# A recurrent layer's gate products and convolution, redistributed between VectorE, ScalarE and GpSimd

## The edit

The product of the second direction (`gate_u` for direction 1) goes from VectorE to GpSimd (`pool_u`), as the last operation of each pass of GpSimd's loop. The centre tap of the first 768 of 2304 elements goes from ScalarE to VectorE, for tiles 2 to 15. The context's three taps are taken out of `conv_taps` and stand with that centre piece in `conv_ctx`, which VectorE runs between the forward and the backward scan. The centre piece counts on a semaphore that the first layer used before (`r_cx`).

```diff
@@ names
+        CM = 768
+        r_cx, cx_had = v_ex, 8 * NH
@@ GpSimd
+        def pool_u(e, c):
+            i = 2 * c + 1
+            e.wait_ge(r_w, i + 1)
+            e.wait_ge(r_v, i + 1)
+            e.wait_ge(r_u, i)
+            e.tensor_tensor(out=RG[i % 4], in0=RG[i % 4], in1=RT[i % 2], op=ALU.mult).then_inc(r_u, 1)
...
                     pool_gate(e, c - 1)
                 if c + 2 < NCT:
                     cast_x(e, c + 2)
+                if c < NCT:
+                    pool_u(e, c)
@@ ScalarE, act_center
-            e.activation(out=RX[c % 3], in_=XL, func=AF.Identity, scale=cw2, bias=cb).then_inc(r_ct, 1)
+            e.activation(out=RX[c % 3][:, CM:NT], in_=XL[:, CM:NT], func=AF.Identity, scale=cw2, bias=cb).then_inc(r_ct, 1)
@@ VectorE
+        def conv_ctx(e, c):
+            xc = RX[c % 3]
+            if c >= 3:
+                e.wait_ge(r_w, 2 * (c - 3) + 2)
+                if c >= 5:
+                    e.wait_ge(ld_xc, 16 * (c - 4))
+            e.wait_ge(r_xl, c + 1)
+            e.wait_ge(r_ct, c + 1)
+            e.tensor_scalar(out=xc[:, 0:CM], in0=XL[:, 0:CM], scalar1=rgv[:, c, 2:3], scalar2=rgv[:, c, 4:5], op0=ALU.mult,
+                            op1=ALU.add).then_inc(r_cx, 1)
+            for i, (tap, sh) in enumerate(((0, -2), (1, -1), (3, 1))):
+                lo, hi = max(0, -sh), -max(0, sh)
+                if i == 0:
+                    e.wait_ge(r_cx, cx_had + c - 1)
+                else:
+                    e.wait_ge(r_tc, 2 * c + i)
+                mm = e.scalar_tensor_tensor(out=xc[:, lo:256 + hi], in0=XL[:, lo + sh:256 + hi + sh], scalar=rgv[:, c, tap:tap + 1],
+                                            in1=xc[:, lo:256 + hi], op0=ALU.mult, op1=ALU.add)
+                mm.then_inc(r_tc if i < 2 else r_cc, 1)
+
         def conv_taps(e, c):
             xc = RX[c % 3]
             for i, (tap, sh) in enumerate(((0, -2), (1, -1), (3, 1))):
-                cw = rgv[:, c, tap:tap + 1]
                 lo, hi = max(0, -sh), -max(0, sh)
-                if i == 0:
-                    e.wait_ge(r_ct, c + 1)
-                else:
+                if i > 0:
                     e.wait_ge(r_tl, 2 * c + i)
...
-                if i > 0:
-                    e.wait_ge(r_tc, 2 * c + i)
-                mm = e.scalar_tensor_tensor(out=xc[:, lo:256 + hi], in0=XL[:, lo + sh:256 + hi + sh], scalar=cw, in1=xc[:, lo:256 + hi],
-                                            op0=ALU.mult, op1=ALU.add)
-                mm.then_inc(r_tc if i < 2 else r_cc, 1)
...
-        def gate_u(e, c, d):
-            i = 2 * c + d
+        def gate_u(e, c):
+            i = 2 * c
...
             for c in range(NCT + 1):
                 if c > 0:
                     scan_f(e, c - 1)
+                if c + 2 < NCT:
+                    conv_ctx(e, c + 2)
+                if c > 0:
                     scan_b(e, c - 1)
...
                     gate_w(e, c, 1)
-                    for d in range(2):
-                        gate_v(e, c, d)
-                        gate_u(e, c, d)
+                    gate_v(e, c, 0)
+                    gate_u(e, c)
+                    gate_v(e, c, 1)
```

More of the change, by code:

```diff
@@ L1774, in conv_taps @@
             for i, (tap, sh) in enumerate(((0, -2), (1, -1), (3, 1))):
-                cw = rgv[:, c, tap:tap + 1]
                 lo, hi = max(0, -sh), -max(0, sh)
-                if i == 0:
-                    e.wait_ge(r_ct, c + 1)
-                else:
+                if i > 0:
                     e.wait_ge(r_tl, 2 * c + i)
-                mm = e.scalar_tensor_tensor(out=xc[:, 256 + lo:NT + hi], in0=XL[:, 256 + lo + sh:NT + hi + sh], scalar=cw,
-                                            in1=xc[:, 256 + lo:NT + hi], op0=ALU.mult, op1=ALU.add)
+                mm = e.scalar_tensor_tensor(out=xc[:, 256 + lo:NT + hi], in0=XL[:, 256 + lo + sh:NT + hi + sh],
+                                            scalar=rgv[:, c, tap:tap + 1], in1=xc[:, 256 + lo:NT + hi], op0=ALU.mult, op1=ALU.add)
                 mm.then_inc(r_tl if i < 2 else r_cl, 1)
-                if i > 0:
-                    e.wait_ge(r_tc, 2 * c + i)
-                mm = e.scalar_tensor_tensor(out=xc[:, lo:256 + hi], in0=XL[:, lo + sh:256 + hi + sh], scalar=cw, in1=xc[:, lo:256 + hi],
-                                            op0=ALU.mult, op1=ALU.add)
-                mm.then_inc(r_tc if i < 2 else r_cc, 1)
         def conv_head(e, c):
```

## The computation

```python
def _conv_centred(xb, conv_w, conv_b):
    y = lax.conv_general_dilated(xb, conv_w[:, None, :], window_strides=(1,), padding=[(2, 1)], ...)
    return y + conv_b

def rglru_mixer(h_ctx, h_lat, ...):
    def prep(hh):
        xb, g = jnp.split(hh @ w_in, 2, axis=-1)
        return _conv_centred(xb, conv_w, conv_b), g
    def coeffs(xb, d):                     # d: direction, forward 0, backward 1
        r = sigmoid(xb @ w_a[d] + b_a[d]); ig = sigmoid(xb @ w_x[d] + b_x[d])     # blocks of 256
        log_a = -RG_C * r * softplus(-lam[d])
        return exp(log_a), sqrt(-expm1(2.0 * log_a)) * (ig * xb)
    def readout(hsum, g):
        return (hsum * silu(g)) @ w_out
    # context and latents: conv, coeffs, then h[t] = a[t] * h[t-1] + u[t] in both directions;
    # the latents' scans start from the last state of the context's scan of the same direction
    return readout(h_forward + h_backward, g_l)
```

## The kernel as it stood

| | us |
|---|---|
| Time, median of 3 runs | 1833.91 (1833.02 to 1837.85) |
| Span of the profiled execution, slowest core (core 6) | 1837.0 |
| Spans of the 8 cores | 1827.2 to 1837.0 |
| VectorE busy, 1250 to 1350 | 99.16 of 100 |
| ScalarE busy, 1250 to 1350 | 93.58 of 100 |
| TensorE busy, 1250 to 1350 | 77.39 of 100 |
| GpSimd busy, 1250 to 1350 | 33.51 of 100 |
| Forward scans of the layer, first and last start | 1215.9 and 1731.6 (16) |

### Profiler output for the unedited kernel

One profiled execution on the slowest core, in us unless ns is written; L12 is line 12 of the kernel. 1 busy time (PEld: TensorE's weight loads), 2 busy tenths in 40 slices (PEclk: granted clock), 3 DMA queues, 4 the chain that ended last, 5 costly groups with the idle time before them and its releaser, 6 DMA issues.

```text
span 1837.0 us, 35370 instructions; the slowest of 8 cores (1827.2 to 1837.0 us)
## 1 busy us (share of the span) xinstructions
PE 1586.0 (86%) x10464; PEld 852.7 (46%) x10464; DVE 1520.2 (83%) x1956; ACT 1276.3 (69%) x1795; POOL 561.4 (31%) x744
## 2 busy tenths in 40 slices
PE   1799999999999999999988998887777777757987
PEld 0366556666566665566655444333233232322433
DVE  2776887988789888888877765499999999997986
ACT  2766667766678667777765333699999999998522
POOL 1034443445334444443442000032342342332000
PEclk9699999999999999999997998999999999988989
DMA  9522154431346323443238553224334334336256
GB/s 207 128 33 45 32 78 66 74 55 32 62 66 92 41 41 56 60 66 55 37 119 192 161 201 123 29 42 67 47 57 63 48 59 61 48 57 196 65 152 198
DMA packets 161778, 152.15 MB, mean 83 GB/s; under 512 B 100772, under 2 KB 133668, under 8 KB 159798
## 3 DMA queue, kind: packets, MB, share of 16 engines
q0 software_dynamic: 77216, 62.79, 24.6%
q1 hardware_dynamic: 81304, 78.69, 15.0%
q10 hardware_dynamic: 3072, 8.39, 1.5%
HBM read 164.20 MB, written 40.30 MB: 111 GB/s over the span
## 4 chain that ended last, share of the span: by engine, by line
PE 47%; DVE 17%; issue 16%; ACT 14%; POOLq 2%; POOL 2%; DMA 1%; DVEq 1%; ACTq 0%; SPq 0%
PE ps L809 21%; PE ps L732 6%; PE ps L684 5%; DVE arena L1859 4%; PE ps L832 3%; DVE arena L1853 3%; DVE arena L1825 3%; PE ps L1079 2%; ACT arena L1380 2%; ACT arena L1274 2%; ACT arena L1385 2%; POOLq L477 2%; ACT arena L1414 2%; DVE arena L1602 1%; PE ps L847 1%
## 5 line engine op out<-in xcount | busy, mean ns | idle before, releaser
L809 PE MATMUL ps<-arena 128*128 128x512 bf16 (+1 forms) x2560 | 537.0, 360 | 13.9 <-ACT arena L1228 5.4
L809 PEld LDWEIGHTS ps<-arena 128*128 128x128 bf16 x2560 | 241.0, 98 | 245.7 <-issue 32.3
L510 POOL TENSOR_SCALAR arena<-arena,small 128x512 f32<-128x512 f32 (+1 forms) x160 | 201.6, 1263 | 317.4 <-ACT arena L1236 316.5
L1079 PE MATMUL ps<-arena 128*128 128x512 bf16 (+1 forms) x640 | 179.5, 402 | 78.6 <-ACT arena L1380 63.2
L1380 ACT ACTIVATE arena<-ps,rgvh 128x512 f32<-128x512 f32 (+1 forms) x320 | 181.1, 655 | 25.1 <-DVE arena L1825 16.1
L1602 DVE SCALAR_TENSOR_TENSOR arena<-arena,small,ps 128x128 f32<-128x128 f32 x512 | 148.1, 339 | 20.7 <-ACT arena L1274 5.1
L585 POOL TENSOR_TENSOR arena<-arena 128x2048 f32<-128x2048 f32 x14 | 65.9, 4705 | 323.9 <-DVE arena L1835 323.9
L1021 PE MATMUL ps<-arena 128*128 128x512 bf16 (+1 forms) x640 | 132.7, 368 | 28.5 <-DVE arena L1786 25.5
L530 POOL TENSOR_SCALAR arena<-arena,small 128x128 bf16<-128x128 f32 x352 | 126.0, 375 | 99.2 <-DVE arena L1602 51.8
L1236 ACT ACTIVATE arena<-ps 128x512 f32<-128x512 f32 (+1 forms) x160 | 85.5, 554 | 100.4 <-PE ps L809 100.2
L1079 PEld LDWEIGHTS ps<-arena 128*128 128x128 bf16 x640 | 54.1, 104 | 202.9 <-issue 195.1
(11 more groups left out here) (175 smaller groups left out, 3237.8 us busy)
## 6 DMA issues: line engine op xcount, KB each, us to landing
arena<-hgw POOLq DMA_DIRECT2D x32, 512.0 KB, 9.9
arena<-adaw POOLq DMA_DIRECT2D x12, 1024.0 KB, 10.9
arena<-x SPq DMA_DIRECT2D x4, 2048.0 KB, 31.9
arena<-rgw POOLq DMA_DIRECT2D x32, 256.0 KB, 9.4
arena<-x SPq DMA_DIRECT2D x16, 512.0 KB, 6.0
x<-arena SPq DMA_DIRECT2D x16, 512.0 KB, 3.1
arena<-x SPq DMA_DIRECT2D x64, 128.0 KB, 3.7
out<-arena ACTq DMA_DIRECT2D x64, 128.0 KB, 2.4
```

Source lines behind the costliest of these rows:

```text
L510: e.tensor_scalar(out=sv, in0=sv, scalar1=c1v[:, h:h + 1], scalar2=c0v[:, h:h + 1], op0=ALU.mult, op1=ALU.add).then_inc(g_FR, 1)
L809: mm = e.matmul(pj_bank(h, t)[:, 0:sz], lhsT=wq[:, kc, i * 128:(i + 1) * 128], rhs=hT0[:, kc, s0:s0 + sz], start=(kc == 0), stop=(kc == 7))
L1079: mm = e.matmul(PU[u % 3][:, 0:sz], lhsT=axb[hh % 2][:, (axi * 2 + d) * 2 + ic, ao * 128:(ao + 1) * 128], rhs=xcb[hh % 2][:, ic, s0:s0 + s ...
```

## Timing with the edit

Slower: a run takes 2.6% more time than it did.

| | before | after |
|---|---|---|
| Time, median, us | 1833.47 (1832.91 to 1837.85) | 1881.19 (1881.01 to 1884.35) |
| Span of the profiled execution, slowest core, us | 1837.0 (core 6) | 1879.3 (core 5) |
| VectorE, ScalarE, GpSimd busy in 1250 to 1624, us of 374 | 370.54, 353.09, 122.81 | 340.64, 324.19, 214.64 |

The changed kernel is slower by 47.7 us, a ratio of 1.0262 (95% interval 1.0244 to 1.0279).

What follows compares the result with a forecast made beforehand. VectorE paces the recurrent stage; GpSimd's product, waiting for the scan, lengthens its period from 34.2 to 37.0 us. Terms +36, -2.6, -5 and +5 sum to +34, giving 1868 us, range 1853 to 1888.

Steps and rivals of the forecast that it cites:

- The direction: Whole kernel: slower with chance 0.89, same 0.06, faster 0.05.
- the mechanism of the ordinary periods: Recurrent stage: GpSimd's product waits for the forward scan, then delays the backward scan; period 37.0 us, +2.8.
- the last two periods: Last channels, without context work: ScalarE paces them, and the change gives back 5 us there.
- the others: Remaining terms of the sum: +36 us in 13 periods, -2.6 before the first scan, +5 before the last backward scan.
- GpSimd's product and VectorE's scan shut each other out: Between the scans: product waits 4.95 us, then runs 5.2; context's work covers 2.6 and the backward scan waits for the rest.
- The period: Time from one forward scan to the next: 34.2 us before, 37.0 after, +2.8 in 13 periods, +36.
- the context's work brings no gain by itself: Latent taps end 0.6 us sooner but their successor stays tied to GpSimd's 4.55 + 4.10 us; 34.3 us, no gain.
- The two ends: Start and end of the recurrent stage: -2.6 us before the first scan, +5 before the last backward scan.

## Review

### Why the prediction was right, and where one of its terms missed

The prediction said 1868 us with a range of 1853 to 1888; 1881.2 was measured. The direction and the mechanism of the ordinary periods were right. The sum was 13 us short: one term, that of the last two periods, was off by 22 us and had the wrong sign, and the others were 3, 1 and 4 us too large. That the time still lay inside the range is in part luck: the 22 us alone would have made it 1890, and the smaller errors, 8 us the other way, brought it back.

**The main cause: GpSimd's product and VectorE's scan shut each other out.** The prediction held that the product, released when the scan starts, would wait for the scan's 4.95 us, run about 5.2 and keep the backward scan waiting. The trace has the product at 9.50 us and the backward scan waiting 2.27 us for it. With the product held back until the forward scan had ended it took 5.06 us and ended 5.2 us after the scan instead of 4.85, and the kernel was 54.0 us over the kernel before instead of 47.7. So the move took 2.56 us off VectorE and put 4.85 us of GpSimd between the two scans, the second of which needs the product. With the product moved to GpSimd and nothing else changed, VectorE waited 5.03 us between its scans, the period was 34.2 - 2.56 + 5.03 = 36.7 us, and the kernel took 1885.6 us where the one before took 1835.2 beside it. This accounts for 32.9 of the 47.7 us; 15.4 more come at one place near the end, from a weight load that the product delays (below). The Trainium skill, "SBUF — State Buffer", section "Who interferes with whom", says that a VectorE instruction with two SBUF inputs contends with a GpSimd instruction that reads SBUF, that the lock on the ports they share is exclusive, and that the order of issue decides who blocks. The traces agree: the scan kept its 4.95 us and the product waited; and where GpSimd's gate came first, the gate pass of VectorE waited (4.35 us instead of 2.55, with the product back on VectorE). The centre piece and the context's taps, which read PSUM, took 1.05 and 1.67 us beside the product, whichever had begun first.

**The period: forecast +2.8, measured +2.5.** It was 34.2 us and became 36.7, 32.9 us in 13 periods against a forecast of 36. The product ended 4.85 us after the scan, not 5.2, and the context's work covered 2.8 us of the time to the backward scan, not 2.6. The rows that the forecast names give only 2.3 for that work (0.9 for the centre piece and three taps of 0.47); the centre piece took 1.05, and short gaps between the operations make up the rest.

**That the context's work brings no gain by itself was right.** The prediction let the latents' taps end sooner, but tied their successor to the end of GpSimd's gate. With the product back on VectorE and the rest of the change kept, the kernel took 1869.5 us and the period 37.0: the centre piece (1.05 us, forecast 0.9) and the taps between the scans are paid in full. Either half alone costs 2.5 to 2.75 us per period, both together 2.5, since the context's work then stands in a wait that is there anyway. The losses overlap and must not be added.

**The step that failed: the last two periods.** The prediction took the last two periods to be paced by ScalarE and to give back 5 us. They cost 17.1 us more: 15.4 in the first (55.6 us against 40.2) and 1.7 in the second. The change puts the product at the end of GpSimd's pass, so the weight loads of the next pass are issued behind it. In the ordinary periods that costs nothing (36.7 us with the loads put ahead of the product, too). Near the end no convolution input is left to project, and TensorE takes the last tile's output gate directly behind that of the tile before: it stood idle from 1679.05, the load of these weights was issued at 1695.12, and TensorE began at 1699.84, after 20.79 us. Meanwhile ScalarE had no gates to evaluate, and VectorE waited 14.27 us for them. With the loads ahead of the product and nothing else changed the kernel took 1865.6 us, 30.4 over the kernel before instead of 47.7, and the interval was 38.4 us. So the late load cost 17 us. The forecast gain of 5 us did not come without it either: the 38.4 us are 1.8 less than before the change, but the next interval was 1.7 more, and the two together took 71.1 us against 71.2 (69.5 to 71.3 over the eight cores). With the product back on VectorE they took 69.0 to 70.1 us. What held back the rest of the 5 us stays open.

**The two ends.** From the layer's tail taps of the first tile to its first scan the change gave 3.2 us (66.3 before, 63.1 after, core 5; forecast 2.6). The last backward scan waited 5.01 us (forecast 5), but this moved the end by less than 1 us. Before, VectorE stood idle for 5.18 us after its last readout product, since TensorE was still busy with the output projection; on core 5, before and then after:

```profile
1743.58 0.69 DVE L1567 TENSOR_TENSOR arena<-ps,arena 128x512 f32<-128x512 f32 x1 [5.18 <-PE ps L732]
```

```profile
1794.47 0.69 DVE L1578 TENSOR_TENSOR arena<-ps,arena 128x512 f32<-128x512 f32 x1 [0.63 <-PE ps L743]
```

From the start of the last forward scan to the end it was 104.9 us on this core and is 105.6. The wait mostly went into that slack.

Together: 32.9 + 15.4 + 1.7 - 3.2 + 0.8 = 47.6 us, against 47.7 between the medians. So close an agreement is more than such a sum can promise: the cores of one execution differ by up to 10 us in when they reach the layer.

### What to carry to other kernels

Before an elementwise operation goes from VectorE to GpSimd, look at what VectorE does while it would run. Here that was a scan that reads two tiles from SBUF. The two took turns, and 2.56 us on VectorE became about 5 us between the scans; what ran beside it unhindered was VectorE's work that reads PSUM.

An estimate from the rows, which no run tested by itself, shows how such turns add up. In the kernel before, a period held 25.4 us of VectorE's scans and gate passes, which read two tiles from SBUF, and 8.65 us of GpSimd's sum and gate: 34.05 of 34.2 us. In the changed kernel it was 22.9 and 13.7 us: 36.6 of 36.7. If all of these take turns, their sum is a floor for the period, and the move raised it. It need not be reached: with the product back and the context's work kept between the scans the sum was 34.1 and the period 37.0.

An engine's "busy" can be waiting: 9.5 us beside a scan were 5.06 without it, so compare a span with the same operation elsewhere before its length is believed.

When a longer operation is put into a queue, list what is issued behind it. Here the loads were late in every pass; that was free in the ordinary ones and cost 17 us in one near the end, where the pipeline had nothing else to run. The ends of a pipeline need their own look.

### What was not expected of the hardware

TensorE's granted clock in the stretch 1250 to 1624 was 0.94 before and 0.87 after. In single stretches of the changed kernel it was 1.00 from 1416 to 1420, after TensorE had been busy without a break since 1408.22, and 0.50, the lower of its two levels (1.2 GHz), from 1408 to 1412, just after 5.52 us of waiting for weights:

```profile
1408.00:1412.00 4.00, 3.78 (x9) 1.31 (x10) 3.80 (x2) 3.98 (x3) 3.92 (x1) 0.50 0.43 85
1412.00:1416.00 4.00, 4.00 (x19) 1.82 (x18) 3.99 (x2) 3.99 (x3) 3.88 (x1) 0.94 0.01 4
```

(One stretch for each line: its length, then busy time of TensorE, its weight loads, VectorE, ScalarE and GpSimd, the granted clock, the share of DMA and GB/s.) The 24 products behind this wait took 7.42 us in the changed kernel; the same 24 took 5.46 in the kernel before, where they ran without a wait ahead of them and the granted clock was 0.99 (1398 to 1404). The slow stretch did not lie on the path here: with the loads put ahead of the product the 24 took 5.34 us, and the ordinary period stayed at 36.7 us.
